# Scoring cached keys in the first retention pass, split between GpSimd and VectorE

## The chip, the cores and the metric

The kernel runs on the eight cores of one Trainium2 chip, one program on all of them, with no exchange between cores. Each core computes its own share of the output from full inputs in HBM. The metric is device time in microseconds of the slowest core; lower is better.

## What is computed

One layer of a hybrid decoder: a prompt of 2048 positions and, on each core, one token of a sample with a cache of 4096 positions. Cut to what matters here:

```python
z = rms_norm(x, norm_g) @ w_in          # ret_q ret_k ret_v ret_gate diff_q diff_k diff_v diff_gate
o_ret  = retention(rope(ret_q), rope(ret_k), ret_v)          # 4 heads, decay per head
dq, dk = rope(rms_norm(diff_q, g_q)), rope(rms_norm(diff_k, g_k))
o_diff = (softmax(dq0 @ dk0.T) - lam * softmax(dq1 @ dk1.T)) @ diff_v   # 4 heads, two 64-wide maps each
y = x + concat(norm(o_ret) * silu(ret_gate), norm(o_diff) * silu(diff_gate)) @ w_out
# the sample: keys and values also come from pages of a cache
k_all = concat(cache_k[page_table].reshape(4096, 4, 2, 64), dk)
v_all = concat(cache_v[page_table].reshape(4096, 4, 128),   dv)
```

The scores of the sample's one query against 4096 cached keys (4 heads, 2 maps, 64 columns each) are the subject of the change.

## The kernel before

**Tiling.** Work goes in units: a unit is one tile of 128 rows times one group of 512 weight columns, 24 matmuls (8 chunks of the depth, each as three products of split numbers, L1685 to L1687). The groups come in a fixed order, each with its units:

- units 0 to 2: queries of diff attention (this core's two tiles, then the sample)
- units 3 to 19: the first diff pass, keys and values of heads 0 and 1 for the 16 prompt tiles, then the sample
- units 20 to 22: queries of retention
- units 23 to 39: the first retention pass, 16 tiles and the sample
- units 40 to 56: the second diff pass; units 57 to 73: the second retention pass; then gates and output

Every engine runs a loop over slots s, one for each unit, and all of its work is written out by hand in that loop. The order on an engine is thus fixed; between engines there are only semaphores. In slot s TensorE multiplies unit s, ScalarE and VectorE split the x of the next unit into high and low parts (L738, L1253), and unit s - 1 is taken out of PSUM.

**First diff pass.** ScalarE copies keys to a ring of two buffers (`dk_buf`). GpSimd takes two tiles as a batch: eleven small steps of an inverse square root, two products of 512 columns (L1129, L1130), then rotary (L1146 to L1151). Along with it it makes the row scales (L1120, L1124) from row squares that ScalarE leaves (L759). ScalarE and VectorE then split the keys (L835, L1351), TensorE turns them.

**Retention passes.** For each tile VectorE does half of the rotation (L1340 to L1342) and GpSimd the rest (L1157, L1158); TensorE turns the result, multiplies it with the queries (L1772), VectorE masks the product (L1438, L1439), TensorE accumulates (L1786). In slots 23 to 34 the attention of the first diff pass runs between: scores on TensorE, minimum on VectorE (L1371), exponential on ScalarE (L867), combination on VectorE (L1400), turn (L1739) and product with the values. VectorE also sums weight rows for the sample (L1272, L1275). At the end of a pass outputs are turned and copied (`finish_pair`, slot 41).

**Cached keys.** 16 gathers (L1092, issued by GpSimd, an indirect DMA) bring two pages each: 128 partitions of 1024 columns, 512 KB. VectorE multiplies each with the query row `q_row` in place (L1610) and sums over 64 columns into `scores` (L1611). `LATE = 12` of them fall into the first diff pass, one a slot from 6 to 17, in a ring of four places; the last four into slots 26, 28, 30 and 32, in two places, one in `o_all` and one in `dk_buf`. Five steps in slots 33 to 37 (`sample_stats`) then find the least score and take the exponential. The cached values follow in slots 42 to 57.

On VectorE the keys come last in a slot but for the row sums:

```python
            attend(s, 1)
            for g in key_loads(s):
                ...
                dve.wait_ge(loaded, count)
                link(dve.tensor_tensor(x, x, bc(q_row[:].unsqueeze(1), [P, 2, 512]), ALU.mult))
                dve.tensor_reduce(scores[:, 2 * g:2 * g + 2, :], ..., AX, ALU.add).then_inc(keys_used, 1)
            ...
            if s <= RET_NORM_AT:
                add_rows(s)
```

On GpSimd a slot is: row norms, rotation of the tile before (`rotate`), gathers (`gather_ahead`), then norms and rotary of a batch.

## Time and profile before

| what | us |
|---|---|
| median of 3 runs (lowest to highest) | 727.63 (726.69 to 729.05) |
| profiled execution: span of its slowest core, first to last instruction | 719.9 |
| spans of the eight cores in it | 709.2 to 719.9 |
| busy in that span: TensorE, VectorE, ScalarE, GpSimd | 618.3, 472.4, 355.9, 327.0 |

The profiled execution has no time of its own beside its span. A run's time also holds what lies around the span, and the median of the runs is 7.7 us longer than the span. Busy time is an average over stages with different limits; the stages are therefore read one by one. In a timeline a row gives start, duration, engine, line, operation and tiles, and in brackets how long the engine had been idle before and what ended that. PE is TensorE, DVE VectorE, ACT ScalarE, POOL GpSimd.

### The profile page before, as it was taken

The numbers are of one execution on the slowest core, as the hardware profiler recorded it, in microseconds if no ns is written. First come the engines' busy times: TensorE is split into PE (matmuls) and PEld (weight loads), VectorE is DVE, ScalarE is ACT, GpSimd is POOL, SyncE is SP. The second block draws the span as 40 slices with busy tenths as digits, with TensorE's granted clock in tenths as the row PEclk, the third lists the DMA queues.
The fourth block names the chain that finished last, engine by engine and source line by source line (L and its number), as shares of the span: only waits on it lengthen the run. The fifth ranks groups of instructions, "written<-read, shape, count | busy, mean of one in ns | idle before, by whom it ended". The sixth has DMA issues, their size and how long they took to land.

```text
span 719.9 us, 9209 instructions; the slowest of 8 cores (709.2 to 719.9 us)
## 1 busy us (share of the span) xinstructions
PE 618.3 (86%) x2881; PEld 476.5 (66%) x2881; DVE 472.4 (66%) x826; ACT 355.9 (49%) x781; POOL 327.0 (45%) x636
## 2 busy tenths in 40 slices
PE   3576789887688999999999899988999899978695
PEld 2344667675566787778786667756778678855483
DVE  2375457778765667594666765585457558588777
ACT  3273356666553433434655546673343344367460
POOL 5068778878752110011258887895000000144414
PEclk9579989999989999999999999999999999988997
DMA  8933669772713334324165565523325221741330
GB/s 151 250 142 135 233 209 298 247 231 72 244 39 121 95 125 120 106 68 154 63 202 173 171 189 179 189 85 95 96 58 152 79 67 38 228 148 71 127 111 33
DMA packets 41196, 100.67 MB, mean 140 GB/s; under 512 B 4502, under 2 KB 18554, under 8 KB 41148
## 3 DMA queue, kind: packets, MB, share of 16 engines
q1 hardware_dynamic: 35884, 82.67, 35.9%
q0 software_dynamic: 5136, 17.39, 8.6%
q8 instruction: 23, 0.38, 0.2%
q14 instruction: 25, 0.20, 0.1%
q10 hardware_dynamic: 128, 0.03, 0.0%
HBM read 90.33 MB, written 9.74 MB: 139 GB/s over the span
## 4 chain that ended last, share of the span: by engine, by line
PE 23%; POOL 10%; DVE 9%; ACT 4%; issue 4%; ACTq 0%; DVEq 0%; POOLq 0%
PE ps_z L1685 5%; PE ps_z L1686 5%; PE ps_z L1687 5%; PE ps_score L1748 1%; DVE sb_row_sum L1275 1%; ACT sb_p_all L956 1%; DVE sb_qT L1364 1%; PE ps_os L1786 1%; POOL sb_dk_buf L1130 1%; DVE sb_w_lo L1260 1%; PE ps_score L1728 1%; POOL sb_nt_t L246 1%; PE ps_inner L1772 1%; POOL sb_dk_buf L1129 1%; PE ps_score L1739 1%
## 5 line engine op out<-in xcount | busy, mean ns | idle before, releaser
L1685 PE MATMUL ps_z<-sb_w_hi,sb_x_hi 128*128 128x512 f32 x576 | 249.9, 434 | 30.4 <-DVE sb_x_lo L1253 17.8
L1686 PE MATMUL ps_z<-sb_w_lo,sb_x_hi 128*128 128x512 f32 x576 | 233.4, 405 | 0.0
L1687 PE MATMUL ps_z<-sb_w_hi,sb_x_lo 128*128 128x512 f32 x576 | 233.3, 405 | 0.0
L1253 DVE TENSOR_TENSOR sb_x_lo<-sb_x_raw,sb_x_hi 128x512 fp32r<-128x512 f32 x144 | 105.8, 737 | 92.3 <-ACT sb_x_hi L738 90.7
L1685 PEld LDWEIGHTS ps_z<-sb_w_hi,sb_x_hi 128*128 128x128 f32 x576 | 113.3, 197 | 63.7 <-DVE sb_x_lo L1253 12.7
L1687 PEld LDWEIGHTS ps_z<-sb_w_hi,sb_x_lo 128*128 128x128 f32 x576 | 113.1, 196 | 26.1
L1686 PEld LDWEIGHTS ps_z<-sb_w_lo,sb_x_hi 128*128 128x128 f32 x576 | 113.5, 197 | 20.3 <-issue 0.5
L738 ACT CAST sb_x_hi<-sb_x_raw 128x512 fp32r<-128x512 f32 x144 | 89.2, 621 | 70.8 <-PE ps_z L1687 48.2
L1157 POOL TENSOR_TENSOR sb_sk<-sb_sk,sb_turned_part 128x128 f32<-128x128 f32 x20 | 11.1, 555 | 130.1 <-DVE sb_turned_part L1342 130.0
L1157 POOL TENSOR_TENSOR sb_sk<-sb_sk,sb_z_sq 128x128 f32<-128x128 f32 x20 | 11.0, 548 | 125.0 <-DVE sb_z_sq L1342 124.7
L867 ACT ACTIVATE sb_p_all<-ps_score,sb_block_stats 128x1024 f32<-128x1024 f32 x24 | 26.8, 1117 | 72.4 <-DVE sb_block_stats L1371 72.4
L1340 DVE TENSOR_TENSOR sb_sk<-sb_kz,sb_table 128x256 f32<-128x256 f32 x40 | 18.0, 451 | 36.6 <-ACT sb_kz L821 34.0
L1371 DVE TENSOR_REDUCE sb_block_stats<-ps_score 128x1 f32<-128x1024 f32 x24 | 29.4, 1224 | 15.4 <-PE ps_score L1731 10.0
L1317 DVE TENSOR_REDUCE sb_ssq<-sb_z_sq 128x4 f32<-128x256 f32 (+1 forms) x37 | 16.2, 439 | 32.0 <-ACT sb_z_sq L795 24.2
L915 ACT COPY sb_kT_r<-ps_turn 128x256 f32<-128x256 f32 x34 | 12.7, 372 | 38.0 <-PE ps_turn L1759 38.0
L902 ACT COPY sb_aT<-ps_score 128x1024 f32<-128x1024 f32 x12 | 12.2, 1016 | 38.8 <-PE ps_score L1739 38.8
L849 ACT CAST sb_kT<-ps_inner 128x512 fp32r<-128x512 f32 x32 | 18.8, 589 | 23.6 <-PE ps_inner L1705 23.6
L1728 PE MATMUL ps_score<-sb_kT,sb_qT 128*128 128x512 f32 x48 | 24.0, 499 | 6.4 <-DVE sb_o_all L1425 4.3
L1786 PE MATMUL ps_os<-sb_sk,sb_v_r 128*128 128x272 f32 (+15 forms) x128 | 23.9, 309 | 3.3 <-DVE sb_sk L1439 3.3
L1772 PE MATMUL ps_inner<-sb_qT_r,sb_kT_r 128*128 128x256 f32 (+15 forms) x128 | 23.5, 305 | 2.7 <-ACT sb_kT_r L915 2.7
L1772 PEld LDWEIGHTS ps_inner<-sb_qT_r,sb_kT_r 128*128 128x128 f32 x128 | 20.6, 193 | 7.6 <-ACT sb_kT_r L915 5.3
L1260 DVE SCALAR_TENSOR_TENSOR sb_w_lo<-sb_w_raw,sb_norm_g_cols,sb_w_hi 128x512 fp32r<-128x512 f32 x24 | 20.4, 894 | 7.6 <-ACT sb_w_hi L749 7.6
(317 smaller groups left out, 1194.9 us busy)
## 6 DMA issues: line engine op xcount, KB each, us to landing
sb_x_raw<-x_turned SPq DMA_DIRECT2D x72, 512.0 KB, 4.6
sb_p_all<-x_rows SPq DMA_DIRECT2D x18, 512.0 KB, 6.0
sb_w_raw<-w_all SPq DMA_DIRECT2D x14, 512.0 KB, 6.1
sb_v_d<-w_all SPq DMA_DIRECT2D x12, 512.0 KB, 7.3
sb_p_all<-w_all SPq DMA_DIRECT2D x10, 512.0 KB, 6.3
out_k<-sb_dk_buf SPq DMA_DIRECT2D x16, 256.0 KB
out_v<-sb_v_d SPq DMA_DIRECT2D x8, 512.0 KB
sb_table<-c_rope_ret SPq DMA_DIRECT2D x37, 64.0 KB, 4.1
```

What stands on the lines that cost most here:

```text
L738: act.copy(x_hi[n % X_RING][:], x_raw[x % 2][:, 4 * half:4 * half + 4, :]).then_inc(x_high, 1)
L867: act.activation(p_all[:, m, u, :], score_bank[:], ACT.Exp, bias=unit_min[:, m, u:u + 1], scale=-1.0, accum_out=sums[:, m, u:u + 1]).then_ ...
L1157: pool.tensor_tensor(y[:, :, 0, :], y[:, :, 0, :], turned[j % 2][:, :, 0, :], ALU.subtract)
L1253: dve.tensor_tensor(x_lo[n % X_RING][:], x_raw[x % 2][:, 4 * half:4 * half + 4, :], x_hi[n % X_RING][:], ALU.subtract).then_inc(x_low, 1)
L1260: dve.scalar_tensor_tensor(out=w_lo[n % W_RING][:], in0=src, scalar=norm_g[:, n % DC:n % DC + 1], in1=hi.bitcast(F32), op0=ALU.mult, op1=A ...
L1371: dve.tensor_reduce(unit_min[:, m, u:u + 1], score_bank[:], AX, ALU.min).then_inc(min_ready, 1)
L1685: pe.matmul(z[:], hi(c), w_hi[w % W_RING][:], start=(c == 0), stop=False)
L1686: pe.matmul(z[:], hi(c), w_lo[w % W_RING][:], start=False, stop=False)
L1687: last = pe.matmul(z[:], lo(c), w_hi[w % W_RING][:], start=False, stop=(c == DC - 1))
L1728: pe.matmul(dst, qT[:, head, 2 * m, own], keys, start=True, stop=False)
L1772: last = pe.matmul(inner_bank[:, at:(h + 1) * OWN], kT_r[j % 2][:, h, :], qT_r[:, 2 * pair + h, STEP * t:OWN], start=True, stop=True)
L1786: last = pe.matmul(os_bank[h][:, STEP * t:OWN + KEPT], v_r[(j - 6) % 3][:, h * P:(h + 1) * P], sk[j % SK_RING][:, h, STEP * t:OWN + KEPT], ...
```

## The change

The sixteen loads all move to the first retention pass, one a slot from 24 to 37 and two in slot 38, in a ring of two places (`o_all` and `dk_buf`). The product goes from VectorE to GpSimd, behind its rotation and the next gather of the slot; VectorE waits for it and sums. The statistics move behind that, to slots 39 to 43. Waits are added where buffers are now used later: ScalarE waits for all keys before it fills `dk_buf` for the second diff pass and before it writes the sample's outputs into `o_all`, for the exponential before it splits the weights, and TensorE waits for the pass's output copies before the second statistics step.

```diff
-LATE = 12
-KEYS_AT = [FIRST[G_D0] + 3 + (NT - 3) * x // LATE for x in range(LATE)] + [FIRST[G_R0] + 3 + 2 * x for x in range(LOADS - LATE)]
+KEY_RING = 2
+KEYS_AT = [FIRST[G_R0] + min(x + 1, NT - 1) for x in range(LOADS)]
 STATS_AT = KEYS_AT[-1] + 1
...
     def key_place(g):
-        if g < LATE:
-            return cache_place[g % CACHE_RING], key_loaded[g % CACHE_RING], 16 * (g // CACHE_RING + 1)
-        i, n = (g - LATE) % 2, (g - LATE) // 2
-        return late_place[i], key_loaded[CACHE_RING + i], 16 * (n + 1)
+        i, n = g % KEY_RING, g // KEY_RING
+        return late_place[i], key_loaded[i], 16 * (n + 1)
...
+            if u == FIRST[G_D1]:
+                act.wait_ge(keys_used, LOADS)
...
             act.wait_ge(scored, S_PER_PAIR)
+            act.wait_ge(s_act, 1)
...
             act.wait_ge(fin_turned, n + 1)
+            act.wait_ge(keys_used, LOADS)
...
-                if n >= LATE + 2:
-                    pool.wait_ge(keys_used, n - 1)
-                elif n == LATE:
+                if n >= KEY_RING:
+                    pool.wait_ge(keys_used, n - KEY_RING + 1)
+                elif n == 0:
                     pool.wait_ge(row_ready, 1)
                     pool.wait_ge(w_low, DC)
-                elif n == LATE + 1:
+                else:
                     pool.wait_ge(part_low, D_TURN_INDEX["k", 0, NT - 1] + 1)
                     for i in range(2):
                         pool.wait_ge(k_stored[i], 16 * (NT // 4))
-                elif n >= CACHE_RING:
-                    pool.wait_ge(keys_used, n - CACHE_RING + 1)
...
-            for at, first, ring in ((KEYS_AT[:LATE], 0, CACHE_RING), (KEYS_AT[LATE:], LATE, 2), (VALUES_AT, LOADS, CACHE_RING)):
+            for at, first, ring in ((KEYS_AT, 0, KEY_RING), (VALUES_AT, LOADS, CACHE_RING)):
                 places = min(2, ring) if s < at[0] else ring + len([x for x in at if x < s])
...
+        def scale_keys(g):
+            if g == 0:
+                pool.wait_ge(normed, 2)
+            place, loaded, count = key_place(g)
+            pool.wait_ge(loaded, count)
+            x = place.rearrange("p (t x) -> p t x", t=2)
+            pool.tensor_tensor(x, x, bc(q_row[:].unsqueeze(1), [P, 2, 512]), ALU.mult).then_inc(keys_scaled, 1)
...
                 if norms_at + (1 if b < 2 else 0) == s:
                     rope(b)
+            for g in key_loads(s):
+                scale_keys(g)
...
             for g in key_loads(s):
-                if g == 0:
-                    dve.wait_ge(normed, 2)
-                place, loaded, count = key_place(g)
-                dve.wait_ge(loaded, count)
-                x = place.rearrange("p (t x) -> p t x", t=2)
-                link(dve.tensor_tensor(x, x, bc(q_row[:].unsqueeze(1), [P, 2, 512]), ALU.mult))
+                place, _, _ = key_place(g)
+                dve.wait_ge(keys_scaled, g + 1)
                 dve.tensor_reduce(scores[:, 2 * g:2 * g + 2, :], place.rearrange("p (t s d) -> p t s d", t=2, d=DH), AX, ALU.add
                                   ).then_inc(keys_used, 1)
...
                 pe.wait_ge(s_dve, 3)
+                pe.wait_ge(fin_kept, 2)
```

## Rows read from the trace of the kernel before

**Rows 1.** Busy time by stage: stretch, its length, each engine's busy us, clock, DMA.

```profile
57.30:169.40 112.10, 90.51 (x409) 70.18 (x408) 72.28 (x101) 61.96 (x135) 90.00 (x196) 0.95 0.66 216
...
312.40:346.30 33.90, 33.36 (x192) 28.48 (x193) 22.14 (x57) 12.28 (x28) 6.33 (x10) 1.00 0.35 103
```

**Rows 2.** Timeline of GpSimd in the first diff pass.

```profile
107.18 1.38 POOL L1092 DMA_INDIRECT sb_p_all<-cache_k,sb_pages  x1 [0.90 <-POOL sb_dk_buf L1151]
...
110.32 0.22 POOL L1120 TENSOR_SCALAR sb_nt_x<-sb_ms 128x2 f32<-128x2 f32 x1 [0.39 <-ACT sb_p_all L759]
...
114.99 1.06 POOL L1124 COPY sb_rstd<-sb_nt_y 128x2 f32<-128x2 f32 x1
...
124.68 0.38 POOL L1120 TENSOR_SCALAR sb_nt_x<-sb_ms 128x2 f32<-128x2 f32 x1 [0.18 <-ACT sb_p_all L759]
...
155.11 1.18 POOL L1120 TENSOR_SCALAR sb_nt_x<-sb_ms 128x2 f32<-128x2 f32 x1 [1.50 <-ACT sb_p_all L759]
...
167.47 0.22 POOL L1120 TENSOR_SCALAR sb_nt_x<-sb_ms 128x1 f32<-128x1 f32 x1 [0.26 <-POOL sb_dk_buf L1151]
```

**Rows 3.** Timeline of ScalarE in the first diff pass.

```profile
121.29 0.41 ACT L835 CAST sb_split_parts<-sb_dk_buf 128x256 fp32r<-128x256 f32 x1 [0.26 <-POOLq L1152]
```

**Rows 4.** Timeline of VectorE in the first diff pass, one load of keys.

```profile
114.78 1.23 DVE L1610 TENSOR_TENSOR sb_p_all<-sb_p_all,sb_q_row 128x1024 f32<-128x1024 f32 x1
116.04 1.22 DVE L1611 TENSOR_REDUCE sb_scores<-sb_p_all 128x16 f32<-128x1024 f32 x1
```

**Rows 5.** Timelines of VectorE and GpSimd at the start of the first diff pass.

```profile
75.52 0.69 DVE L1326 TENSOR_TENSOR sb_q_row<-sb_q_row,sb_gqk 128x512 f32<-128x512 f32 x1
...
77.54 1.11 POOL L1092 DMA_INDIRECT sb_p_all<-cache_k,sb_pages  x1 [0.27 <-issue]
78.66 0.34 POOL L1146 TENSOR_TENSOR sb_rope_a<-sb_q_row,sb_rope_diff 128x64 f32<-128x64 f32 x1
```

**Rows 6.** Products on GpSimd, and VectorE beside one (a line's durations, min/median/max).

```profile
102.44 1.30 POOL L1130 TENSOR_TENSOR sb_dk_buf<-sb_dk_buf,sb_gqk 128x512 f32<-128x512 f32 x1
...
187.40 1.11 POOL L1129 TENSOR_TENSOR sb_dk_buf<-sb_dk_buf,sb_nt_y 128x512 f32<-128x512 f32 x1
...
213.61 0.73 POOL L1130 TENSOR_TENSOR sb_state_s<-sb_state_s,sb_gqk 128x256 f32<-128x256 f32 x1
...
L1341 DVE TENSOR_TENSOR sb_turned_part<-sb_kz,sb_table x3: 284/285/1131, 187.5 to 206.2; 128x128 f32<-128x128 f32 x3
```

**Rows 7.** Timelines of VectorE and GpSimd in the first retention pass after attention.

```profile
323.59 0.75 DVE L1275 SCALAR_TENSOR_TENSOR sb_row_sum<-sb_w_lo,sb_xs,sb_row_sum 128x512 f32<-128x512 f32 x1
...
342.75 0.43 DVE L1340 TENSOR_TENSOR sb_sk<-sb_kz,sb_table 128x256 f32<-128x256 f32 x1 [2.01 <-ACT sb_kz L821]
...
344.08 0.91 POOL L1158 TENSOR_TENSOR sb_sk<-sb_sk,sb_z_sq 128x128 f32<-128x128 f32 x1
...
346.94 0.69 DVE L1253 TENSOR_TENSOR sb_x_lo<-sb_x_raw,sb_x_hi 128x512 fp32r<-128x512 f32 x1 [2.03 <-ACT sb_x_hi L738]
```

**Rows 8.** Timelines of VectorE and TensorE in slots 38 and 39.

```profile
349.64 0.43 DVE L1340 TENSOR_TENSOR sb_sk<-sb_kz,sb_table 128x256 f32<-128x256 f32 x1 [2.00 <-ACT sb_kz L821]
...
354.09 0.41 DVE L1340 TENSOR_TENSOR sb_sk<-sb_kz,sb_table 128x256 f32<-128x256 f32 x1
...
357.64 0.65 PE L1786 MATMUL ps_os<-sb_sk,sb_v_r 128*128 128x48 f32 x4 [0.38 <-DVE sb_sk L1439]
```

**Rows 9.** Timeline of VectorE in the first attention: combinations in slots 24 and 33.

```profile
219.10 1.29 DVE L1400 SCALAR_TENSOR_TENSOR sb_p_all<-sb_p_all,sb_block_stats 128x1024 f32<-128x1024 f32 x1
...
314.65 2.48 DVE L1400 SCALAR_TENSOR_TENSOR sb_p_all<-sb_p_all,sb_block_stats 128x1024 f32<-128x1024 f32 x2
```

**Rows 10.** Waits from 180 to 345 us: who for whom, total, times, longest.

```profile
PE ps_score L1739 <- DVE sb_p_all L1400: 2.6, 2, 1.8
ACT sb_scores L1047 <- DVE sb_scores L1473: 2.2, 1, 2.2
```

**Rows 11.** Gathers into the key buffer, 200 to 320 us: issue to landing.

```profile
DMA to landing us min/median/max: 4.1/5.8/7.4
```

More of the change, by code:

```diff
@@ L476, in program @@
     state_loaded, state_new, state_stored, fin_stored = (sem(n) for n in ("state_loaded", "state_new", "state_stored", "fin_stored"))
-    key_loaded, value_loaded = ([sem(f"{n}_loaded{i}") for i in range(k)] for n, k in (("key", CACHE_RING + 2), ("value", CACHE_RING)))
-    keys_used, vals_used = sem("keys_used"), sem("vals_used")
+    key_loaded, value_loaded = ([sem(f"{n}_loaded{i}") for i in range(k)] for n, k in (("key", KEY_RING), ("value", CACHE_RING)))
+    keys_scaled, keys_used, vals_used = sem("keys_scaled"), sem("keys_used"), sem("vals_used")
     weight_high, weight_low, value_high, value_low = (sem(n) for n in ("weight_high", "weight_low", "value_high", "value_low"))
@@ L857, in exponential @@
             if b == 0 and u == 0:
-                act.wait_ge(keys_used, LATE)
                 act.wait_ge(w_low, DC * (G_R0 + 1))
```

## The prediction

> **What bounds the kernel now.** I read the span of each core first (709.2 to 719.9 us, none apart from the others, so the slowest can stand for all), then busy time by stage, then the timelines of GpSimd, VectorE and ScalarE at the two places that the change touches. Units are those of the unit list: 3 to 18 are the first diff pass, 23 to 38 the first retention pass, and slot s is the turn in which TensorE does unit s.
>
> The two passes have different limits [rows 1]. In the first diff pass GpSimd is busy 90.0 of 112.1 us and TensorE only 90.5; in the last units of the first retention pass TensorE is busy 33.36 of 33.90 us and GpSimd 6.33. So work is taken from a pass where GpSimd has none to spare and given to one where it has nearly everything to spare; the question is what waits for it there.
>
> In the diff pass the reader should see a closed loop [rows 2, 3]. GpSimd starts the norms of a batch of two tiles at 110.32 and is released there by ScalarE's square of the next rows (L759). When rotary is done, ScalarE, which stood 0.26 us for it, goes on at 121.29 with the split, the turned copy and its square, and releases GpSimd again at 124.68. One turn is 14.36 us: about 10.9 on GpSimd and 3.4 on ScalarE. The gathers stand after rotary and before the wait for the square (107.18) [rows 2], so they lie inside those 3.4 us. VectorE's key work is not on the loop either, but its product is felt there: GpSimd's copy of two columns (L1124) began at 114.99 and ended at 116.05, when VectorE's key product, begun at 114.78, had ended at 116.01 [rows 2, 4].
>
> **The change, part by part.**
>
> *Taken from the diff pass: 12 products of 1.23 us and 12 sums of 1.22 us on VectorE, and 12 gathers on GpSimd's queue* [rows 4]. VectorE's 29 us are worth nothing by themselves, since it is no part of the loop. The products' hold on GpSimd is: nearly all of that 1.06 us copy, say 0.9, for each batch; of a batch's two products one falls into GpSimd's 10.9 us, the other beside the gathers. The 12 products make six such batches, 5.4 us. The gathers between batches are covered by ScalarE's 3.4 us, so they give nothing; if that cover were gone, they would be worth 2.4 us a batch. The first two are different: they end just before 78.66, the second issued at 77.54, ahead of rotary of the sample's query, whose input was scaled by VectorE at 76.21 [rows 5]. Rotary, and with it the first batch of keys, starts 78.66 - 76.3 = 2.4 us earlier. Sum: -7.8 us. Bounds: nothing if the loop is held by the loads of x once GpSimd is quicker, and -16 if every batch falls to the 12.4 us of the one turn that had no gather before it (155.11 to 167.47) [rows 2]. The 6.3 MB that leave the pass (of about 24) [rows 1] speak against the first bound.
>
> *The price of a product on GpSimd.* No row shows one of 1024 columns. Two full streams took 0.73 us at 256 columns and 1.30 at 512 [rows 6], so 0.57 more for 256, and 1.30 + 2 x 0.57 = 2.44 us for 1024. Lower bound 2.1 (twice the 1.11 of the product with one factor a group, L1129, less the fixed 2 x 0.73 - 1.30 = 0.16), upper 3.3 (2.44 and a hold of 0.85 as in the next paragraph). I take 2.44. The same product on VectorE takes 1.23 [rows 4].
> The Trainium skill, GPSIMD Engine Reference, section Engine selection, says that an elementwise product of a tile belongs on VectorE, GpSimd being about half as quick, which is a rule against this change; its table in section Elementwise has 4497 ns for 2048 columns, so an estimate of 2.25 here, and by that the loss below would be 1 us smaller.
>
> *Whoever runs first holds the other.* VectorE's L1341 took 1.13 us instead of 0.28 when it began 0.12 us after GpSimd's 1.11 us product [rows 6]. So a 2.44 us product can hold any VectorE instruction with two SBUF inputs for up to 2.4 us.
>
> *Put into the retention pass: 16 units, each with one gather, one product on GpSimd and one sum on VectorE, and a new wait.* VectorE now waits in each of slots 24 to 38 until GpSimd has multiplied that load. GpSimd does that behind its rotation (which needs VectorE's L1342 of the same slot) and behind the next gather. Queued behind the waiting sum on VectorE are the row sums and the next slot's split of x and rotation; TensorE waits for those. So there is a new loop: VectorE turns, GpSimd turns, gathers, multiplies, VectorE sums, splits x, turns again. Its length: L1340's start to L1158's end 342.75 to 344.99 = 2.24 [rows 7], gather 1.2 (1.11 and a short idle time) [rows 5], product 2.44, sum 1.22 [rows 4], x split 0.69: 7.8 us. Through slot 35 two row sums of 0.75 lie behind it [rows 7]: 9.3. Now the units take 6.89 without them (342.75 to 349.64) [rows 7, 8].
>
> While attention runs the loop fits into the slot (nine slots from the combine of slot 24 at 219.10 to that of slot 33 at 314.65, 10.6 us each) [rows 9]; VectorE even saves 1.2 us in the four slots that score keys there now. The one place where I see a charge is slot 24: the product is ready as VectorE's combine (L1400) starts at 219.10, and TensorE already stands for combines [rows 10]. If the product comes first, the combine is 2.4 us late. Take +2.5 for all of attention; bounds 0 and 5 (a second such hit).
>
> From slot 33 on the loop is longer than the unit. There the two combines from 314.65 [rows 9] let the product in between them (first 1.24 to 315.9, product to 318.3, second to 319.5); then x split 0.7, sum 1.2, row sums 1.5, x split 0.6: turning in slot 34 starts at 323.5. Then 332.8, 342.1, 349.9 and 357.7 for slots 35 to 38, where it was 349.64 for slot 38 [rows 8]: 8 us late. Slot 38 takes two loads, and the gather of the second is issued only there: GpSimd has turned at about 360.5 (2.24 and 0.6 for the weight splits beside it), issues, multiplies load 14 until 364.2, and waits for load 15 until 360.5 + 5.8 = 366.3 (landings of gathers in this pass were 4.1 to 7.4 us, median 5.8) [rows 11]. Product and sum end at 370, so slot 39 starts turning at 370 instead of 354.09. TensorE waits in slot 39 for what follows the turning already now (0.38 us for L1439) [rows 8], so nearly all of the 15.9 us comes through: +15. Bounds: +11 (product 2.1, landing 4.1) and +21 (product 3.3, landing 7.4).
> The Trainium skill, DMA: Bandwidth & Descriptors, section Anatomy of one DMA, gives 2.0 us plus bytes / 436e3 for such a transfer, an estimate of 3.2 here, which the landings above do not bear out; by it the wait for load 15 would vanish and the loss be 2 us smaller.
>
> *Moved: the sample's score statistics*, from slots 33 to 37 to 39 to 43. Five short steps on VectorE and an exponential for which ScalarE stood 2.2 us [rows 10]. They now meet the end of the retention pass, where TensorE's second step also waits for both copies of ScalarE's outputs; TensorE waits for those in the same slot anyway. Slot 42 starts the second diff pass's loop on GpSimd, so a delay there counts: +0.6, bounds 0 and 2.2. The other new waits (ScalarE on all keys before it fills the key buffer in slot 41, before the sample's outputs, and the weights' split on the exponential) are over by then: nothing, unless load 15 is later than I think. Gathers 0 and 1 are issued in slot 22 behind the wait for the last key split and the key stores on SyncE's queue, with GpSimd idle there: nothing.
>
> Sum: -7.8 + 2.5 + 15 + 0.6 = +10.3 us on the profiled span of 719.9, so 730.2, plus the 7.7 by which the median of the runs, 727.6, lies above that span: 738.
>
> **Rivals.** *Faster: the diff pass gives more than the retention pass takes.* If all seven full turns fall from 14.4 to 12.4 us, that is 14 + 2.4 = 16.4, against 11 + 1 for a cheap product and quick landings: 723. It decides where the loop of rows 2 gets under about 13 us. For it: the 12.4 us turn. Against it: that turn had no square to wait for, and ScalarE's 3.4 us stay. *The new wait does not bind:* if TensorE's queue of x halves let it run ahead of VectorE, the end of the retention pass would cost nothing, -7.8 + 2.5 + 0.6: 723 too. Against it: TensorE needs VectorE's masked scores of the same slot [rows 8]. *Even:* gain and loss within 2 us of each other. *Worse: the product holds VectorE in the attention units too.* Each of about ten units loses 0.85 us, as L1341 did [rows 6], in minima for which ScalarE and TensorE wait: 738 + 8.5 = 747.
>
> **How the numbers follow.** Forecast 0.58 (732 to 744), worse 0.12, even 0.12, faster 0.15, the wait does not bind 0.03. 0.3%, or 2.2 us, is about what a measurement of this kernel can tell from no change; so faster 0.18, same 0.12, slower 0.70. A range of 724 to 749 leaves out about 0.12 below and 0.06 above.
>
> **What would show it.** In the profile after: GpSimd's turn in the first diff pass near 13.4 us, and no 1 us copies in it; rotary of the query 2.4 us earlier; GpSimd's products at about 2.4 us; VectorE's sums standing for GpSimd in slots 34 to 38, none or little before; TensorE idle there, with units of 8 to 9 us, and one gap of several us before slot 39's outputs. The forecast is wrong if those sums do not wait, if the diff pass is shorter by over 12 us, or if the second diff pass, of which nothing is changed, takes another time than now.

## The result and the profile after

| | before | after |
|---|---|---|
| median time, us | 727.16 (4 runs) | 734.95 (4 runs) |
| ratio after / before | | 1.0134, 95% interval 1.0096 to 1.0173 |
| profiled span, us | 719.9 | 734.0 |
| GpSimd's turns in the first diff pass (from the start of one batch to the next), sum of seven, mean of 8 cores, us | 106.0 (104.6 to 107.3) | 100.3 (96.6 to 105.2) |
| from the rotation of slot 24 to that of slot 39, core 7, us | 137.0 | 155.3 |

The change costs about 1.3%, 9.7 us by the ratio; the medians are 7.8 us apart (1.1%, within the interval). Ratios here and below leave out executions in which the cores of one die ran at a lower clock, such as one of the four after (766.66 us), while the medians of the table hold all four. The pass that gave the work away is shorter and the pass that took it is longer, as forecast, and the second is the larger.

Where one engine's instruction takes longer because one of the other runs beside it, the text below calls it a hold.

**First diff pass.** GpSimd's timeline on core 3, where nothing else intervenes; L1148 is a step of the query's rotary, L1119 starts a batch, L1123 is the copy of two columns, the bracket is idle time and its releaser.

```profile
65.87 0.77 POOL L1148 TENSOR_TENSOR sb_q_row<-sb_q_row,sb_rope_diff 128x64 f32<-128x64 f32 x1
...
67.58 0.23 POOL L1119 TENSOR_SCALAR sb_nt_x<-sb_ms 128x2 f32<-128x2 f32 x1 [0.26 <-POOL sb_q_row L1150]
...
80.64 0.21 POOL L1119 TENSOR_SCALAR sb_nt_x<-sb_ms 128x2 f32<-128x2 f32 x1 [3.37 <-ACT sb_p_all L757]
...
94.36 0.22 POOL L1119 TENSOR_SCALAR sb_nt_x<-sb_ms 128x2 f32<-128x2 f32 x1 [3.52 <-ACT sb_p_all L757]
98.98 0.19 POOL L1123 COPY sb_rstd<-sb_nt_y 128x2 f32<-128x2 f32 x1
...
107.64 0.21 POOL L1119 TENSOR_SCALAR sb_nt_x<-sb_ms 128x2 f32<-128x2 f32 x1 [3.51 <-ACT sb_p_all L757]
```

Against [rows 2]: the copy that took 1.06 us takes 0.19, the gathers between batches are gone and in their place GpSimd stands 3.5 us for ScalarE's square, so their going gained next to nothing there, as forecast. The full turns are 13.1 to 14.2 us here (94.36 to 107.64 is 13.3); they were 13.8 to 15.6, with one of 16.7. From batch start to the end of its rotary, six batches took 67.9 us on core 0 and take 61.8. The rotary of the query starts 2.3 us earlier, counted from the batch before it (14.3 us behind its start, 16.6 before), but it now runs beside three splits of x on VectorE and takes 3.1 us where it took 2.0; so the first batch of keys starts only 1.2 us earlier.

On six cores (all but 0 and 3) one of the later turns is long all the same (15.9 to 18.8 us; on core 7 also one of 17.6). Core 7, the same place, ScalarE, VectorE, GpSimd and TensorE, then busy time by stretch (its length, busy us of PE, PEld, DVE, ACT and POOL, granted clock, DMA share, GB/s).

```profile
104.45 0.47 ACT L789 ACTIVATE sb_v_d<-ps_z,sb_rstd 128x256 f32<-128x256 f32 x1 [2.19 <-DMA out_k<-sb_dk_buf]
```

```profile
106.86 1.48 DVE L1363 TENSOR_TENSOR sb_split_parts<-sb_aT,sb_split_parts 128x256 fp32r<-128x256 f32 x1
...
212.65 3.21 DVE L1409 SCALAR_TENSOR_TENSOR sb_p_all<-sb_p_all,sb_block_stats 128x1024 f32<-128x1024 f32 x1
...
247.36 3.13 DVE L1404 TENSOR_SCALAR sb_block_stats<-sb_block_stats 128x2 f32<-128x2 f32 x1
...
321.28 0.42 DVE L1349 TENSOR_TENSOR sb_sk<-sb_kz,sb_table 128x256 f32<-128x256 f32 x1
...
327.18 1.22 DVE L1616 TENSOR_REDUCE sb_scores<-sb_o_all 128x16 f32<-128x1024 f32 x1 [3.72 <-POOL sb_o_all L1217]
...
330.37 0.42 DVE L1349 TENSOR_TENSOR sb_sk<-sb_kz,sb_table 128x256 f32<-128x256 f32 x1
...
336.39 1.22 DVE L1616 TENSOR_REDUCE sb_scores<-sb_dk_buf 128x16 f32<-128x1024 f32 x1 [4.01 <-POOL sb_dk_buf L1217]
...
339.57 0.42 DVE L1349 TENSOR_TENSOR sb_sk<-sb_kz,sb_table 128x256 f32<-128x256 f32 x1
...
354.87 0.42 DVE L1349 TENSOR_TENSOR sb_sk<-sb_kz,sb_table 128x256 f32<-128x256 f32 x1
...
364.86 1.22 DVE L1616 TENSOR_REDUCE sb_scores<-sb_dk_buf 128x16 f32<-128x1024 f32 x1 [1.72 <-POOL sb_dk_buf L1217]
365.99 0.42 DVE L1349 TENSOR_TENSOR sb_sk<-sb_kz,sb_table 128x256 f32<-128x256 f32 x1
```

```profile
106.47 1.59 POOL L1129 TENSOR_TENSOR sb_dk_buf<-sb_dk_buf,sb_gqk 128x512 f32<-128x512 f32 x1
...
212.45 2.33 POOL L1217 TENSOR_TENSOR sb_o_all<-sb_o_all,sb_q_row 128x1024 f32<-128x1024 f32 x1
...
248.06 2.40 POOL L1217 TENSOR_TENSOR sb_dk_buf<-sb_dk_buf,sb_q_row 128x1024 f32<-128x1024 f32 x1
...
331.27 0.46 POOL L1156 TENSOR_TENSOR sb_sk<-sb_sk,sb_z_sq 128x128 f32<-128x128 f32 x1 [4.12 <-DVE sb_z_sq L1351]
331.69 1.01 POOL L1157 TENSOR_TENSOR sb_sk<-sb_sk,sb_z_sq 128x128 f32<-128x128 f32 x1
332.86 1.07 POOL L1091 DMA_INDIRECT sb_o_all<-cache_k,sb_pages  x1 [0.15 <-issue]
333.95 2.40 POOL L1217 TENSOR_TENSOR sb_dk_buf<-sb_dk_buf,sb_q_row 128x1024 f32<-128x1024 f32 x1
...
357.69 1.35 POOL L1091 DMA_INDIRECT sb_dk_buf<-cache_k,sb_pages  x1
359.07 2.39 POOL L1217 TENSOR_TENSOR sb_o_all<-sb_o_all,sb_q_row 128x1024 f32<-128x1024 f32 x1
362.49 2.34 POOL L1217 TENSOR_TENSOR sb_dk_buf<-sb_dk_buf,sb_q_row 128x1024 f32<-128x1024 f32 x1 [1.03 <-DMA sb_dk_buf<-cache_k,sb_pages]
```

```profile
108.40 0.75 PE L1710 MATMUL ps_inner<-sb_ident_r,sb_split_parts 128*128 128x128 f32 x4 [3.27 <-DVE sb_split_parts L1363]
...
215.92 1.09 PE L1744 MATMUL ps_score<-sb_ident,sb_p_all 128*128 128x128 f32 x8 [3.73 <-DVE sb_p_all L1409]
```

```profile
94.30:104.73 10.43, 9.69 (x50) 7.74 (x49) 3.73 (x7) 5.74 (x14) 5.77 (x19) 1.00 0.88 214
104.73:108.40 3.67, 0.40 (x3) 0.01 (x1) 2.57 (x3) 2.22 (x6) 3.37 (x6) 0.93 1.00 254
108.40:114.62 6.22, 6.22 (x17) 4.96 (x18) 1.45 (x3) 3.74 (x9) 1.59 (x6) 0.50 0.44 114
...
365.99:371.52 5.53, 2.93 (x10) 2.64 (x11) 5.02 (x12) 1.26 (x4) 1.77 (x2) 0.50 0.00 0
```

The first line of each of the four fences of single engines tells it, with the first three stretches: ScalarE waits 2.19 us for a store of keys, VectorE's split of the last keys (L1363) comes late behind it and falls under a product of GpSimd's norms, so that it takes 1.48 us; TensorE stands 3.27 us for it, and for the next 6.22 us the granted clock is 0.50 (1.2 GHz). The same instruction takes 1.48 us on just the six cores with a long turn; on core 3 it comes ahead of GpSimd's products and takes 0.42.

**First retention pass.** In the same fences of VectorE and GpSimd: L1409 is the combine of slot 24, L1349 starts a slot's rotation (slots 34, 35, 36, 38 and 39 here), L1616 is the new sum; L1156 and L1157 are GpSimd's rotation, L1091 its gather, L1217 its product. The waits from 310 to 385 us (who for whom, total, times, longest):

```profile
PE ps_os L1791 <- DVE sb_sk L1448: 10.7, 4, 6.8
DVE sb_scores L1616 <- POOL sb_dk_buf L1217: 9.7, 3, 4.0
DVE sb_scores L1616 <- POOL sb_o_all L1217: 7.7, 2, 4.0
```

The loop of the forecast can be followed in slot 35: VectorE turns at 330.37, GpSimd from 331.27, gather, product until 336.35, sum at 336.39, row sums, next turn at 339.57: 9.2 us. TensorE's wait for masked scores, 0.38 us in [rows 8], is now 6.8 at its longest. In slot 24 the combine, 1.29 us in [rows 9], takes 3.21 beside the product that began 0.2 us before it, and TensorE stands 3.73 us for it (1.8 in [rows 10]).

A second hold stands in slot 27: L1404, a step on two columns, takes 3.13 us, from 0.70 us ahead of the product's start to the product's end. In the kernel before it is this row of VectorE:

```profile
250.73 0.17 DVE L1395 TENSOR_SCALAR sb_block_stats<-sb_block_stats 128x2 f32<-128x2 f32 x1
```

The same step is held in slot 33 (3.21 us), both on all eight cores; with half a product (e4) both are 1.1 us shorter.

**After the pass.** In slot 39 TensorE stands 6.82 us for the masked scores, and the granted clock is 0.50 there on core 7 (last stretch above); it is still 0.76 in the 5.3 us behind that, from the next rotation to ScalarE's next split of x, where it was 1.00 before and that stretch took 3.3 us. The slot itself before:

```profile
354.09:359.92 5.83, 4.63 (x28) 3.69 (x27) 4.56 (x12) 4.27 (x10) 1.77 (x2) 1.00 0.25 90
```

From the rotation of slot 39 to that of slot 57 core 7 takes 139.1 us, 136.1 before (means of the eight cores 138.4 and 136.7).

### The profile page after: what moved, and what is told of

The parts are those of the page before. It is cut to its first block and busy times, and to the rows that moved or that the text cites. A ratio compares the mean times of both kernels' runs of the same rounds, so it can differ in the third digit from the quotient of the medians.

```text
span 734.0 us, 9213 instructions; the slowest of 8 cores (719.2 to 734.0 us)
## 1 busy us (share of the span) xinstructions
PE 621.9 (85%) x2881; PEld 479.9 (65%) x2881; DVE 468.4 (64%) x810; ACT 356.4 (49%) x781; POOL 358.6 (49%) x652
## 5 line engine op out<-in xcount | busy, mean ns | idle before, releaser
L1262 DVE TENSOR_TENSOR sb_x_lo<-sb_x_raw,sb_x_hi 128x512 fp32r<-128x512 f32 x144 | 111.4, 775 | 106.8 <-ACT sb_x_hi L736 105.1
L1690 PEld LDWEIGHTS ps_z<-sb_w_hi,sb_x_hi 128*128 128x128 f32 x576 | 113.7, 197 | 63.1 <-DVE sb_x_lo L1262 14.2
L1156 POOL TENSOR_TENSOR sb_sk<-sb_sk,sb_turned_part 128x128 f32<-128x128 f32 x20 | 10.6, 530 | 114.4 <-DVE sb_turned_part L1351 114.2
L1156 POOL TENSOR_TENSOR sb_sk<-sb_sk,sb_z_sq 128x128 f32<-128x128 f32 x20 | 11.0, 550 | 103.7 <-DVE sb_z_sq L1351 103.3
L1380 DVE TENSOR_REDUCE sb_block_stats<-ps_score 128x1 f32<-128x1024 f32 x24 | 29.4, 1224 | 14.5 <-PE ps_score L1736 9.0
L1349 DVE TENSOR_TENSOR sb_sk<-sb_kz,sb_table 128x256 f32<-128x256 f32 x40 | 17.9, 448 | 24.7 <-ACT sb_kz L821 22.2
L1791 PEld LDWEIGHTS ps_os<-sb_sk,sb_v_r 128*128 128x128 f32 x128 | 20.8, 195 | 16.0 <-DVE sb_sk L1448 14.4
L849 ACT CAST sb_kT<-ps_inner 128x512 fp32r<-128x512 f32 x32 | 18.8, 589 | 23.7 <-PE ps_inner L1710 23.7
```

Of the source, the lines that this page charges most:

```text
L849: act.copy(kT[:, :, t * P:(t + 1) * P], src).then_inc(d_kept, 1)
L1156: pool.tensor_tensor(y[:, :, 0, :], y[:, :, 0, :], turned[j % 2][:, :, 0, :], ALU.subtract)
L1262: dve.tensor_tensor(x_lo[n % X_RING][:], x_raw[x % 2][:, 4 * half:4 * half + 4, :], x_hi[n % X_RING][:], ALU.subtract).then_inc(x_low, 1)
L1380: dve.tensor_reduce(unit_min[:, m, u:u + 1], score_bank[:], AX, ALU.min).then_inc(min_ready, 1)
L1690: pe.matmul(z[:], hi(c), w_hi[w % W_RING][:], start=(c == 0), stop=False)
L1791: last = pe.matmul(os_bank[h][:, STEP * t:OWN + KEPT], v_r[(j - 6) % 3][:, h * P:(h + 1) * P], sk[j % SK_RING][:, h, STEP * t:OWN + KEPT], ...
```

## The experiments

A slot's length below is from the start of one rotation to the next on VectorE. e4 and e9 are single executions, for their traces, so they have no ratio. Slots 24 to 34 take 103.1 us before and 109.0 to 110.7 after, slots 34 to 39 take 33.8 and 44.5 to 45.0.

**e1: the product back on VectorE.** From the changed kernel:

```diff
-            for g in key_loads(s):
-                scale_keys(g)
...
-                dve.wait_ge(keys_scaled, g + 1)
+                dve.wait_ge(loaded, count)
+                link(dve.tensor_tensor(x, x, bc(q_row[:].unsqueeze(1), [P, 2, 512]), ALU.mult))
```

> The changed kernel with the product back on VectorE, in the same sixteen units and with the same gathers; VectorE no longer waits for GpSimd. Theory (the end of the retention pass is lost to the loop VectorE turn, GpSimd turn, gather, product, sum): the loop is cut, VectorE's turns of slots 34 to 39 lie some 35 to 38 us apart in all (44.7 in the changed kernel, 33.8 before), with 2.4 us more VectorE work a slot as the rest; the first diff pass keeps its gain (turns of 13 to 14 us); the whole is 8 us faster than the changed kernel, 727 (722 to 731). Rival, the keys themselves cost the retention pass its time (VectorE work, gathers beside it), whoever multiplies: slots 34 to 39 stay at 42 us or more and the whole at 733 or more.

Ratio to before 1.0029 (1.0003 to 1.0055). Slots 34 to 38 fall to 28.6 us on core 2 (33.9 after, 29.3 before): without the wait on GpSimd the loop is gone. But slots 34 to 39 are 40.1 there (38.3 on the quickest core), since slot 38 keeps its second load, and slots 24 to 34 take 107.5 to 109.2 us on cores 0 to 5, little less than after: ten products lie on VectorE there. VectorE's timeline in slot 38:

```profile
336.25 0.43 DVE L1347 TENSOR_TENSOR sb_sk<-sb_kz,sb_table 128x256 f32<-128x256 f32 x1 [0.99 <-issue]
...
340.69 1.22 DVE L1617 TENSOR_TENSOR sb_o_all<-sb_o_all,sb_q_row 128x1024 f32<-128x1024 f32 x1
...
345.35 1.23 DVE L1617 TENSOR_TENSOR sb_dk_buf<-sb_dk_buf,sb_q_row 128x1024 f32<-128x1024 f32 x1 [2.18 <-DMA sb_dk_buf<-cache_k,sb_pages]
...
347.74 0.42 DVE L1347 TENSOR_TENSOR sb_sk<-sb_kz,sb_table 128x256 f32<-128x256 f32 x1
```

The second load is awaited (2.18 us) and the slot takes 11.5 us (9.7 to 10.1 on the other cores). So two things cost the end: the loop through GpSimd and the double slot.

**e2: the gather behind the product.**

```diff
-            gather_ahead(s)
+            if len(key_loads(s)) != 1:
+                gather_ahead(s)
...
             for g in key_loads(s):
                 scale_keys(g)
+            if len(key_loads(s)) == 1:
+                gather_ahead(s)
```

> The changed kernel with GpSimd's product ahead of the next gather instead of behind it, in each slot with one load. Theory of the loop: 1.1 us of gather leave it in slots 34 to 37, so each of those turns comes 8.0 us after the last with row sums (9.1 to 9.2 now) and 6.7 without (7.65 now): 4.4 us less in slots 34 to 39 and the whole 4 us faster than the changed kernel, 731, unless the later issue makes the landing the new wait. Rival, the landing of the load, not the work queued on GpSimd, sets the loop: the gathers are issued 2.4 us later, GpSimd's products stand for a DMA in each of these slots, and the whole is 735 or more.

Ratio 1.0078 (1.0055 to 1.0102), 4 us better than the change, as the loop would have it. On core 2 slots 34 to 37 take 8.6, 7.9, 6.4 and 7.0 us (9.4, 9.2, 7.6, 7.7 after): 4 us less, though in slot 37 the product stands 0.58 us for a landing. Slot 30, though, rose from 10.0 to 13.5 us: without the gather in front the product came ahead of that slot's combine there too, and held the short step before the combine (2.25 us instead of 0.16). The holds of slots 27 and 33 are gone in turn.

**e4: half a product.**

```diff
-            pool.tensor_tensor(x, x, bc(q_row[:].unsqueeze(1), [P, 2, 512]), ALU.mult).then_inc(keys_scaled, 1)
+            pool.tensor_tensor(x[:, 0], x[:, 0], q_row[:], ALU.mult).then_inc(keys_scaled, 1)
```

> The changed kernel with GpSimd multiplying only the first 512 of each load's 1024 columns; the other half is summed unmultiplied. A look at the slope, in the trace. Theory of the loop: the product takes 1.3 us instead of 2.4, and each turn of slots 34 to 38 comes 1.1 us earlier, 5.5 us in all and one more from the second load of slot 38, so slots 34 to 39 take 38 us instead of 44.7. Rival, landings or TensorE set these slots: 43 us or more.

The product takes 1.30 us and slots 34 to 39 take 39.7 us on core 2: 5.2 less, near the 5.5 of the first five slots; the 1 us more that I expected of slot 38's second load did not come, as GpSimd then waits 1.92 us for its landing instead of 0.87.

**e3: the sum one slot later.**

```diff
-KEYS_AT = [FIRST[G_R0] + min(x + 1, NT - 1) for x in range(LOADS)]
+KEYS_AT = [FIRST[G_R0] + x for x in range(LOADS)]
...
             for j in R_OF.get(u, []):
                 rotate(j)
+            for g in key_loads(s - 1):
+                dve.wait_ge(keys_scaled, g + 1)
...
+                                  ).then_inc(keys_used, 1)
```

> The changed kernel with VectorE's sum of a load moved to the next slot, right behind the rotation there, and the loads one slot earlier (slots 23 to 38, one each, so no slot has two). Nobody then waits for a product made in the same slot. Theory of the loop: VectorE's sums stand for nothing, slots 34 to 39 shrink from 44.7 to 34 to 37 us, the attention slots by 1 to 4, and the whole to 722 to 726, under the kernel before, since the 7 us of the first diff pass stay. Rival, the ports: GpSimd's 2.4 us product still holds VectorE once a slot wherever it lies, so slots 34 to 39 stay above 41 us and the whole above 731.

A miss: ratio 1.0233 (1.018 to 1.0286), worse than the change. The end of the pass did what the loop foretold (slots 34 to 39 take 37.4 us on core 2, no sum stands), but slots 24 to 34 rose to 124 to 127 us. Slot 30 on core 7, VectorE, GpSimd and TensorE:

```profile
274.61 1.21 DVE L1587 TENSOR_REDUCE sb_scores<-sb_o_all 128x16 f32<-128x1024 f32 x1
...
277.17 3.98 DVE L1409 SCALAR_TENSOR_TENSOR sb_p_all<-sb_p_all,sb_block_stats 128x1024 f32<-128x1024 f32 x1
```

```profile
277.71 2.35 POOL L1217 TENSOR_TENSOR sb_dk_buf<-sb_dk_buf,sb_q_row 128x1024 f32<-128x1024 f32 x1
```

```profile
281.20 1.97 PE L1744 MATMUL ps_score<-sb_ident,sb_p_all 128*128 128x128 f32 x8 [4.54 <-DVE sb_p_all L1409]
```

The sum, put ahead, made the combine 1.1 us later in its slot, and it was held: 3.98 us instead of 1.28, to 1.1 us behind the product's end, on all eight cores. Its row begins 0.54 us ahead of the product's, as L1404's does above, so it is not the order of the rows' starts that decides; what does is not shown. TensorE stood 4.54 us and its next eight steps took 1.97 us (1.09 in the fence of TensorE above). In the changed kernel the combine of this slot is not held, and the split of x that falls under the product instead (2.85 us) costs nothing: the slot takes 10.0 us as before. On core 7 slot 30 and the one behind it are 9 of the 15 us that slots 24 to 34 lose against e8 (below), where the loads lie in the same slots; the rest was not traced.

**e9: the product of slot 24 behind the combine.**

```diff
+            if g == 0:
+                pool.wait_ge(combined, 1)
```

> The changed kernel with GpSimd's first product (slot 24) waiting for VectorE's combine of that slot, which it ran ahead of; nothing else is moved. A look at the trace. Theory (slot 24 is longer because the product holds the combine): the combine takes 1.3 us instead of 3.2, TensorE stands for it as long as before (1.8 us, 3.7 in the changed kernel), and slot 24 to 25 takes 10.5 us instead of 12.7. Rival, the sum that is then 2.4 us later, or the split of x that falls under the product instead, takes the same time: 12 us or more.

VectorE and TensorE on core 7:

```profile
200.30 1.28 DVE L1411 SCALAR_TENSOR_TENSOR sb_p_all<-sb_p_all,sb_block_stats 128x1024 f32<-128x1024 f32 x1
...
204.47 1.22 DVE L1618 TENSOR_REDUCE sb_scores<-sb_o_all 128x16 f32<-128x1024 f32 x1 [2.28 <-POOL sb_o_all L1219]
```

```profile
201.64 1.09 PE L1746 MATMUL ps_score<-sb_ident,sb_p_all 128*128 128x128 f32 x8 [1.79 <-DVE sb_p_all L1411]
```

Slot 24 takes 9.2 us, what it took before (12.7 after on this core). The hold there cost 3.5 us on five cores and 1.9 on the other three, and the later sum, which now waits 2.28 us, costs nothing.

**e8 and e7: no slot with two loads.** In the changed kernel (e8) and in e1 (e7):

```diff
-KEYS_AT = [FIRST[G_R0] + min(x + 1, NT - 1) for x in range(LOADS)]
+KEYS_AT = [FIRST[G_R0] + x for x in range(LOADS)]
```

> The changed kernel (product on GpSimd, sum in the same slot) with the loads in slots 23 to 38, one each. Theory: slot 38 to 39 falls from 11.1 us to the 7.7 us that the loop takes without row sums, slot 34 to 39 from 44.7 to 41; the whole 3.5 us faster than the changed kernel, 731. Rival, the end of the pass waits for something else (the sample's rotation, TensorE's outputs): no less than 10 us from slot 38 to 39.

> The kernel of e1 (product on VectorE) with the loads one slot earlier, slots 23 to 38 with one each, so that slot 38 has one instead of two. Theory: slot 38 to 39 takes 11.5 us in e1 because the second load is gathered and awaited there; with one load it takes 6 us, and the whole is 5 us faster than e1, 721 to 723, under the kernel before (ratio 0.993). Rival, what makes slot 38 long is VectorE's work ahead of the sample's rotation, or the work comes back in slot 23: the whole stays within 2 us of e1.

e8: slot 38 takes 7.7 us (11.1 after) and slots 34 to 39 take 41.3, as forecast, but the ratio is 1.0123 (1.0096 to 1.015). Most came back in slot 23, where VectorE's sum waits for a GpSimd that is busy with the sample's norms and rotary:

```profile
199.01 1.22 DVE L1616 TENSOR_REDUCE sb_scores<-sb_o_all 128x16 f32<-128x1024 f32 x1 [4.82 <-POOL sb_o_all L1217]
```

e7: slot 38 takes 6.8 us, slots 34 to 39 take 35.4 on most cores, and the ratio is 1.000 (0.9977 to 1.0023), level with before and not under it as I had expected. What the diff pass gives (its turns are as in the change), slots 24 to 34 take back: 107.6 to 110.8 us with ten products and sums on VectorE there instead of four.

**e5: the diff pass without products.** From the kernel before:

```diff
-                link(dve.tensor_tensor(x, x, bc(q_row[:].unsqueeze(1), [P, 2, 512]), ALU.mult))
+                if g >= LATE:
+                    link(dve.tensor_tensor(x, x, bc(q_row[:].unsqueeze(1), [P, 2, 512]), ALU.mult))
```

> The kernel before, with the product of the twelve loads that are scored in the first diff pass left out (gather and sum stay, so these scores lack the query's factor). Theory (the gain of the changed kernel in the first diff pass is the hold of VectorE's product on GpSimd): GpSimd's turns fall to what the changed kernel has, from 15.1, 14.4, 14.4, 15.0, 15.4 to about 13.1 to 14.2 us, 5 us less for the pass; the whole 721 to 723 where the kernel before has 726 or so. Rival, the gathers on GpSimd's queue or the 6.3 MB that they bring hold the pass: the turns stay within 0.3 us of what they are.

Ratio 0.9939 (0.9912 to 0.9965). GpSimd's turns on core 0 are 18.9, 14.3, 13.8, 13.9, 14.4, 14.2, 10.6 us, before 18.9, 15.2, 14.3, 14.7, 15.4, 15.5, 12.4: 6.2 us less, with all gathers in place (means of the eight cores 101.3 and 106.0, with long turns on three cores of e5). The change has 17.6, 13.1, 13.7, 13.7, 14.2, 14.2, 10.6 there: of the 3.0 us that it gains more, 2.5 lie in the first two turns, and that is where the first five gathers lay: two ahead of rotary (1.3 us) and three behind the first batch of keys (1.2).

**e6: the first gathers behind rotary.**

```diff
-            gather_ahead(s)
+            if s != KEYS_AT[0] - 2:
+                gather_ahead(s)
...
+            if s == KEYS_AT[0] - 2:
+                gather_ahead(s)
```

> The kernel before with its first two gathers issued behind the rotary of the sample's query instead of ahead of it. Theory: rotary of the query, and with it the first batch of keys, starts 2.4 us earlier, and the first diff pass is 2.4 us shorter with its later turns unchanged; the whole 2 us faster than before. Rival, the gathers then lie inside the first batch's time or the keys arrive late for the first sums: nothing is won.

Nothing won: ratio 1.0031 (1.0005 to 1.0058), the first turn 21.0 us instead of 18.9, the later ones as before. GpSimd's timeline:

```profile
75.13 0.32 POOL L1151 TENSOR_TENSOR sb_q_row<-sb_q_row,sb_rope_a 128x64 f32<-128x64 f32 x1
76.46 1.19 POOL L1092 DMA_INDIRECT sb_p_all<-cache_k,sb_pages  x1 [1.01 <-issue]
77.95 1.04 POOL L1092 DMA_INDIRECT sb_p_all<-cache_k,sb_pages  x1 [0.30 <-issue]
79.06 0.23 POOL L1120 TENSOR_SCALAR sb_nt_x<-sb_ms 128x2 f32<-128x2 f32 x1
```

Rotary is early, but the first batch of keys starts 3.6 us after it instead of the 0.25 of the change. At this place GpSimd has no gap; the gathers must leave it, not change sides.

**e11 and e10: the products in GpSimd's gap.** Both from the kernel before. Each batch's two products are done by VectorE in the unit in which GpSimd stands between batches; e11 changes only that, e10 also takes the first gathers away by scoring eight loads in the retention pass, on VectorE:

```diff
-LATE = 12
-KEYS_AT = [FIRST[G_D0] + 3 + (NT - 3) * x // LATE for x in range(LATE)] + [FIRST[G_R0] + 3 + 2 * x for x in range(LOADS - LATE)]
+LATE = 8
+KEYS_AT = [FIRST[G_D0] + x for x in [6, 6, 8, 8, 10, 10, 12, 12]] + [FIRST[G_R0] + x for x in [3, 5, 7, 9, 11, 12, 13, 14]]
...
+            for g in [x for x in key_loads(s) if x >= LATE or x % 2 == 0] + [x for x in key_loads(s - 1) if x < LATE and x % 2]:
+                place, _, _ = key_place(g)
...
```

(e11: LATE = 12, loads at 3, 4, 6, 6, 8, 8, 10, 10, 12, 12, 14, 14 of the diff pass, the retention pass as before. Both have three of the change's four waits for buffers used later, all but TensorE's.)

> The kernel before with nothing changed but the unit in which VectorE multiplies: from slot 9 on both loads of a batch in the unit in which GpSimd stands between two batches (slots 6, 7, then two loads each in slots 9, 11, 13, 15, 17), the second sum one unit later. Gathers, loads and the retention pass are as before. Theory of the hold: turns three to seven fall by 4 to 5 us in all, to what they are without products, and the whole is 4 us faster than before (0.994). Rival, what counts is VectorE's time, not when GpSimd is held: the turns stay, within 0.2% of before.

> The kernel before with both key products of a batch done by VectorE in the unit in which GpSimd stands between two batches (slots 9, 11, 13, 15, two loads each, the second sum one unit later); the other eight loads are scored by VectorE in the retention pass, slots 26, 28, 30, 32 and 34 to 37, one each. Theory (the first diff pass loses by the product's hold on GpSimd and by the first two gathers, the end of the retention pass by the wait for GpSimd alone): GpSimd's turns fall to 13 to 14.3 us, slots 34 to 38 stay at 29 us, and the whole is 6 us faster than the kernel before (0.992) and 14 faster than the changed one. Rival, VectorE's two products in one unit come too late for the split of x, or key work in any unit of the retention pass costs: within 2 us of the kernel before.

e11: ratio 1.0015 (0.9981 to 1.0048), a miss. The hold did go: the six batches of the section on the result took 63.5 us of GpSimd on core 0, 67.9 before. But the pair of products now lies beside the gathers. VectorE and GpSimd on core 0:

```profile
112.23 2.52 DVE L1614 TENSOR_TENSOR sb_p_all<-sb_p_all,sb_q_row 128x1024 f32<-128x1024 f32 x2
```

```profile
112.23 1.12 POOL L1096 DMA_INDIRECT sb_sk<-cache_k,sb_pages  x1 [0.92 <-POOL sb_dk_buf L1155]
113.65 2.00 POOL L1096 DMA_INDIRECT sb_sk<-cache_k,sb_pages  x1 [0.30 <-issue]
115.71 0.22 POOL L1124 TENSOR_SCALAR sb_nt_x<-sb_ms 128x2 f32<-128x2 f32 x1
```

The second gather takes 2.00 us instead of 1.02, so it no longer fits the 3.5 us gap, which becomes 4.4, three times; and the stretch from the sample's batch to slot 24, in which slot 17's pair lies, takes 52.6 us (49.4 before). So on core 0 the seven turns are 2.2 us shorter and the stretch behind them is 3.3 us longer; that the pair is what makes it longer was not tried. Cores 3 and 5 also have a long turn of 19 us.

e10: ratio 0.9917 (0.9886 to 0.9949), 717.91 us median: 6 us under the kernel before, 2.1% under the change. GpSimd's turns on core 0 are 17.6, 13.3, 14.4, 14.4, 15.4, 14.6, 11.5 us (101.2 for 106.4; longer than the 13 to 14.3 that I expected, by the same held gathers), and the retention pass, with eight loads in it, is as long as before: slots 24 to 34 take 102.5 us and slots 34 to 39 take 34.0. It beats both kernels. On core 0 the first two turns, now without products and with two gathers instead of five, give 3.2 of the 5.2 us; that the place of the pairs adds anything is not shown.

## Why the prediction was right, and where it was not

**The loop at the end of the retention pass** (+15, bounds 11 to 21): shown. Slots 33 to 39 rose by 14.5 us on core 7 (42.4 to 56.9). Its parts hold one by one: the product 2.40 us (forecast 2.44), slots 34 and 35 with row sums 9.1 and 9.2 (9.3), slots 36 and 37 7.6 and 7.7 (7.8). It is the wait and what is queued in it: with the product on VectorE the slots are as short as before (e1), with the gather or half the product out of it they shrink by just that (e2, e4). The landing in slot 38 was mis-sized: 5.8 taken, the middle of two rows of 4.1 and 7.4, and 4.8 measured (357.69 to 362.49), so that slot took 11.1 and not 12.3.
The estimate of 3.2 us for this transfer by the Trainium skill (DMA: Bandwidth & Descriptors, Anatomy of one DMA) would have left no wait there; the trace does not agree, it has 1.03 us of it. The Trainium skill's rule that such a product belongs on VectorE (GPSIMD Engine Reference, Engine selection) agrees with the runs: 2.40 us against 1.22, and e1 is 1% quicker than the change.

**Attention** (+2.5, bounds 0 to 5): the place was right and the size was not. Slots 24 to 33 rose by 3.9 us on core 7. The step that was off is the price of the hold in slot 24, one product of 2.4; e9 gives 3.5 on that core. Slots 27 and 28 added 1.4 that the forecast does not have: in slot 27 the product holds L1404, which reads one tile only, where the prediction looked at instructions with two SBUF inputs alone. The units that no longer score keys gave 1.3 back. The rival "the product holds VectorE in the attention units too" was right as to the hold, wrong as to the price: in slot 30 it falls on a split of x and costs nothing.

**The first diff pass** (-7.8): the turns are 9.2 and 10.3 us shorter on the two cores with no long turn, between 0.2 and 6.5 on the others, 5.7 in the mean. What takes it back there is the same hold the other way round, which I had not priced: once VectorE's split is a microsecond late, it falls under GpSimd's products, TensorE stands and its granted clock falls. The products' hold was forecast at 5.4; e5, which takes away the products alone, gives 6.2 on core 0. The first gathers were forecast at 2.4, and the first two turns give 2.5 by the comparison with e5, but that agreement is luck: the two gathers ahead of rotary are worth 1.3, as the earlier rotary lies beside VectorE's splits of x, and three more in the second turn are worth 1.2, where the prediction put gathers between batches at nothing. In the later turns they are worth 0.5 in all on core 0; e11 shows that they fill the gap to the brim.

**Behind the pass** (+0.6 for the statistics, bounds 0 and 2.2): from slot 39 to slot 57 it is 1.6 us in the mean of the cores and 3.0 on core 7, so one of the prediction's own signs of being wrong, another time for the second diff pass, did show. All of it lies in the first 36 us; the 103 us behind them are as long as before. On core 7 two of the 3.0 us lie where TensorE's clock is still low after its wait in slot 39, a price of the loop that the forecast put at nothing. What the moved statistics cost by themselves was not tried.

**The total is right in part by luck.** The steps add up to +10.3 and the ratio says +9.7. The two profiled spans are 14.1 us apart (719.9 and 734.0, means of the cores 715.2 and 726.4), 3.8 more than the sum. Against that stands the 7.7 us that was added for the distance from span to median, which was 7.3 before and 1 after; all profiled executions that have a time, of after and of the experiments, lie 1.7 to 1.9 us above their span, so most of the 7.7 was that the profiled execution of before was a quick one. The two errors leave 3 us: 735 for 738. And on core 7, the slowest in both, slot 24 comes 6.5 us earlier, of which the seven turns of the diff pass give 0.2 and 5.5 lie ahead of them; where the first turn starts differs by up to 11.5 us between the cores of the execution before.

**Open:** why VectorE is late against GpSimd in some executions and not in others (six cores in the change, none in e8). A wait for the store of keys is not enough for it: six cores of e8 have one of 1.1 to 1.5 us, and the second long turn of core 7 has none.

## What to carry to other kernels

Work that moves to an idle engine is not free if another engine must wait for it in the same step: write down the closed loop, sum its members, and compare with the step's length. Between VectorE and GpSimd, ask for each long two-input instruction which instruction of the other engine lies beside it: what matters is whether that one is awaited, and a shift of one microsecond can change it. Putting such work where the engine that it would hold stands anyway is not enough if it then lies beside a DMA that GpSimd issues (e11). A long wait of TensorE at the end of a pass can also be paid for in the next one, by its granted clock (0.76 over 5.3 us here).

## What was not expected of the hardware

A sum of 1.2 us moved ahead of VectorE's other work cost some 15 us over ten slots (e3): in slot 30 a combine fell under a product, and TensorE's granted clock fell after its longer wait (a mean of 0.79 in that slot, 1.00 after). The long turns of the diff pass are the same thing in small: a split that comes a microsecond late costs 2 to 5 us.

The product also holds a step on two columns that reads one tile (L1404, 3.13 us instead of 0.17), and it holds that step and the combine of e3 though their rows begin 0.70 and 0.54 us ahead of its own.

GpSimd's issue of a gather is held by VectorE's product as its arithmetic is: 2.00 us instead of 1.02 (e11). The Trainium skill (SBUF — State Buffer, section SBUF: two separate sides) says that whichever of the two engines starts first has the shared ports for its whole instruction, and that GpSimd cannot write descriptors while VectorE runs in a two-port mode. The trace of e11 has such a delay beside a product of two SBUF inputs. Slot 24 of the change goes by the rule on who starts first (the product is 0.2 us ahead and the combine waits); by the starts of the rows, slot 27 of the change and slot 30 of e3 do not.
